# Six gate steps moved to other places in the step list of a fused two-block kernel

**Profiler page.** The page is one execution under the profiler, slowest core; times in us unless marked ns, Lnnn a source line. Parts: engine busy times, 40 slices in busy tenths (PEclk is TensorE's granted clock), DMA queues, the critical chain, the costliest instruction groups (busy, mean ns, idle before and its releaser), DMA issues.

```text
span 1862.9 us, 37886 instructions
## 1 busy us (share of the span) xinstructions
PE 1706.6 (92%) x16822; PEld 919.6 (49%) x16822; DVE 804.7 (43%) x1484; ACT 518.8 (28%) x983; POOL 109.4 (6%) x144
## 2 busy tenths in 40 slices
PE   5999999999989999999999999999999977878896
PEld 3444566454546555556667667544454322323332
DVE  3753144656627466355655555344362221222211
ACT  3810254311127422354453351121231110101010
POOL 0000011010000000100000000000000101010100
PEclk9999989999989999998999999999999999999999
DMA  9221376352110030042222210366469999999997
GB/s 395 81 78 57 130 301 233 152 228 80 45 46 1 23 153 0 18 172 83 77 66 61 71 58 23 115 262 220 193 247 411 416 426 415 422 412 425 417 424 278
DMA packets 48360, 359.25 MB, mean 193 GB/s; under 512 B 8325, under 2 KB 8557, under 8 KB 28736
## 3 DMA queue, kind: packets, MB, share of 16 engines
q1 hardware_dynamic: 35792, 311.51, 41.6%
q0 software_dynamic: 12400, 45.27, 7.3%
HBM read 337.47 MB, written 27.32 MB: 196 GB/s over the span
## 4 chain that ended last, share of the span: by engine, by line
PE 73%; DMA 18%; ACT 4%; DVE 3%; issue 2%; SPq 1%; POOL 0%; ACTq 0%; DVEq 0%; POOLq 0%
PE psum L207 69%; DMA arena<-in_w 18%; PE psum L210 3%; ACT arena L204 3%; DVE arena L154 1%; ACT L204 1%; SPq L143 1%; DVE arena L180 0%; DVE arena L164 0%; DVE arena L172 0%; DVE arena L160 0%; POOL arena L141 0%; DMA arena<-in_tok 0%; DVE arena L168 0%; DVE arena L159 0%
## 5 line engine op out<-in xcount | busy, mean ns | idle before, releaser
L207 PE MATMUL psum<-arena 32*32 32x16 f32 (+12 forms) x16178 | 1629.3, 303 | 144.1 <-DMA arena<-in_w 70.5
L207 PEld LDWEIGHTS psum<-arena 32*32 32x32 f32 (+5 forms) x16178 | 850.1, 133 | 872.0 <-issue 762.2
L204 ACT ACTIVATE arena<-psum 128x512 f32<-128x512 f32 (+5 forms) x334 | 171.4, 513 | 852.3 <-PE psum L207 649.0
L154 DVE TENSOR_TENSOR arena<-arena,psum 128x512 f32<-128x512 f32 (+3 forms) x128 | 64.9, 507 | 408.3 <-PE psum L207 220.3
L154 DVE TENSOR_TENSOR arena<-arena 128x512 f32<-128x512 f32 (+10 forms) x315 | 191.6, 608 | 31.4 <-ACT arena L204 14.6
L204 ACT ACTIVATE arena<-psum,arena 128x128 f32<-128x128 f32 (+3 forms) x221 | 111.7, 505 | 280.5 <-PE psum L210 145.1
L204 ACT ACTIVATE arena<-arena 128x512 f32<-128x512 f32 (+10 forms) x254 | 138.8, 546 | 177.0 <-DVE arena L154 41.9
L154 DVE TENSOR_TENSOR arena<-psum,arena 128x128 f32<-128x128 f32 (+3 forms) x116 | 47.5, 409 | 152.5 <-PE psum L207 139.7
L164 DVE SCALAR_TENSOR_TENSOR arena<-arena 128x512 f32<-128x512 f32 (+7 forms) x162 | 103.5, 639 | 14.3 <-ACT arena L204 8.0
L172 DVE RECIPROCAL arena<-arena 128x1 f32<-128x1 f32 (+4 forms) x71 | 79.0, 1113 | 62.7 <-ACT arena L204 59.0
L210 PE MATMUL psum<-arena 128*128 128x128 f32 x644 | 100.1, 286 | 4.5 <-ACT arena L204 3.2
(11 more groups left out here) (49 smaller groups left out, 177.7 us busy)
## 6 DMA issues: line engine op xcount, KB each, us to landing
arena<-in_w SPq DMA_DIRECT2D x127, 2048.0 KB, 38.2
arena<-in_w SPq DMA_DIRECT2D x48, 256.0 KB, 3.1
arena<-in_w SPq DMA_DIRECT2D x12, 1024.0 KB, 34.8
arena<-kd POOLq DMA_DIRECT2D x28, 256.0 KB, 3.4
gd<-arena SPq DMA_DIRECT2D x24, 256.0 KB, 3.3
arena<-gd SPq DMA_DIRECT2D x24, 256.0 KB, 5.6
arena<-in_w POOLq DMA_DIRECT2D x2, 2048.0 KB, 9.5
kd<-arena POOLq DMA_DIRECT2D x2, 1536.0 KB, 11.5
```

What stands on the lines that cost most here:

```text
L154: return self.ends(self.e.tensor_tensor(out, a, b, op))
L204: return self.ends(self.e.activation(out, a, func, **kw))
L207: return self.ends(self.e.matmul(out, lhs, rhs, start=start, stop=stop))
```

**Old kernel.**

| | before |
|---|---|
| median of 3 runs | 1861.0 us (1854.8 to 1864.82) |
| the profiled execution | 1864.82 us, span 1862.9 us |
| mean granted TensorE clock | 0.969 of full speed |
| TensorE matmul busy | 1706.6 us (92%) |
| VectorE busy | 804.7 us (43%) |
| ScalarE busy | 518.8 us (28%) |
| share of the chain that ended last | PE 73%, DMA 18%, ACT 4%, DVE 3%, issue 2% |

**Task.**

```python
def second_block(...):
    ...
        p_l = modulate(x, norm1_g[l], mod[:, 0], mod[:, 1]) @ w_in[l]
        pool_l, q_l, k_l, v_l, rw_l, gate_l = split_cols(p_l, IN_SPLITS)
        ...
        prep_l = rwkv_prepare(rw_l, *rw_par)
        _, y_l = wkv_bidir(S_c, *prep_l[:6])
        rwo_l = rwkv_output(y_l, prep_l, r_k[l], gn_w[l], gn_b[l])
        mix_l = merge_branches((pool, att_l, rwo_l), gate_l, w_br[l], w_out[l])

def wkv_step(S, inp):
    r, w, k, v, a, b = inp
    sa = jnp.einsum('dbhvk,dbhk->dbhv', S, a)
    S = S * w[..., None, :] + sa[..., None] * b[..., None, :] + v[..., None] * k[..., None, :]
    return S, jnp.einsum('dbhvk,dbhk->dbhv', S, r)

def merge_branches(branches, gates, w_br, w_out):
    g = jax.nn.sigmoid(gates.reshape(B, L, N_BRANCH, D_MODEL))
    merged = g[:, :, 0] * (branches[0] @ w_br[0])
    for n in range(1, N_BRANCH):
        merged = merged + g[:, :, n] * (branches[n] @ w_br[n])
    return merged @ w_out
```

**Patch.** In TENSOR_STEPS six gate steps stand in other places, and in SCALAR_STEPS one gate step stands one place earlier, ahead of `a.021`. The number of gate steps and the order of all other steps are the same. TensorE: one moves from behind `x1.01` to ahead of `gv.001`; one from behind `u1.03` to ahead of `gv.021`; one from ahead of `u2.03` to behind `g2.13`; one from ahead of `kn0.05` to behind `gv.041`; two, behind `x3.05` and behind `gv.150`, move behind `x4.15`, where five then stand in a row ahead of `u4.15` instead of three.

```diff
--- before.py
+++ after.py
@@ -329,19 +329,19 @@
 TENSOR_STEPS = """
 p1.00 p1.10 gate gate gate gate gate g1.00 gate g2.00 gate gate gate g1.10 gv.000 x1.00 a.000 kn0.00 g2.10 gate gate gv.100 u1.00 a.100 x1.10 kn0.10
 kn1.00 u1.10 x2.00 gate p1.01 kn1.10 x2.10 gate p1.11 u2.00 gate x3.00 gate u3.00 gate x4.00 gate u2.10 u4.00 gate x5.00 gate x3.10 u5.00 gate gate
-g1.01 s.000 u3.10 gate m.000 g2.01 gv.001 x4.10 a.001 x1.01 gate u4.10 kn0.01 s.001 u1.01 x5.10 kn1.01 gate u5.10 p1.02 g1.11 s.100 m.001 y.00 g2.11
+g1.01 s.000 u3.10 gate m.000 g2.01 gate gv.001 x4.10 a.001 x1.01 u4.10 kn0.01 s.001 u1.01 x5.10 kn1.01 gate u5.10 p1.02 g1.11 s.100 m.001 y.00 g2.11
 x2.01 gate m.100 gv.010 x1.11 a.010 gv.101 kn0.11 a.101 u1.11 u2.01 kn1.11 gate x3.01 p1.12 u3.01 gate x4.01 gate x2.11 gate s.101 u4.01 u2.11 gate
 m.101 x3.11 y.10 x5.01 gate gv.110 u5.01 a.110 u3.11 gate gate g1.02 s.010 x4.11 gate m.010 g2.02 gate gv.011 u4.11 a.011 x1.02 x5.11 kn0.02 s.011
 gate u5.11 u1.02 kn1.02 g1.12 co.02 s.110 m.011 y.01 g2.12 m.110 x2.02 gate gv.111 gv.020 a.111 a.020 x1.12 kn0.12 s.111 p1.03 u1.12 m.111 y.11 gate
 gv.120 u2.02 a.120 gate x3.02 gate u3.02 kn1.12 co.12 gate x2.12 x4.02 gate p1.13 u4.02 gate u2.12 x5.02 gate x3.12 u5.02 gate g1.03 s.020 u3.12 gate
-m.020 gate g2.03 gate gv.021 x1.03 a.021 x4.12 kn0.03 u1.03 gate s.021 u4.12 kn1.03 co.03 x5.12 x2.03 gate u5.12 p1.04 g1.13 s.120 m.021 y.02 m.120
-x1.13 gv.030 gate u2.03 a.030 u1.13 gv.121 gate a.121 x3.03 g2.13 s.121 gate m.121 y.12 kn0.13 gv.130 kn1.13 a.130 co.13 u3.03 x2.13 gate p1.14 x4.03
+m.020 gate g2.03 gate gate gv.021 x1.03 a.021 x4.12 kn0.03 u1.03 s.021 u4.12 kn1.03 co.03 x5.12 x2.03 gate u5.12 p1.04 g1.13 s.120 m.021 y.02 m.120
+x1.13 gv.030 u2.03 a.030 u1.13 gv.121 gate a.121 x3.03 g2.13 gate s.121 gate m.121 y.12 kn0.13 gv.130 kn1.13 a.130 co.13 u3.03 x2.13 gate p1.14 x4.03
 gate u2.13 u4.03 gate x3.13 x5.03 gate u3.13 u5.03 gate gate gate g1.04 s.030 x4.13 gate m.030 g2.04 gate u4.13 gv.031 x1.04 a.031 x5.13 kn0.04 gate
 u5.13 s.031 u1.04 g1.14 s.130 kn1.04 co.04 gate m.130 x1.14 p1.05 gv.131 u1.14 a.131 m.031 y.03 g2.14 x2.04 gv.040 gate a.040 s.131 kn0.14 kn1.14
 u2.04 gate co.14 m.131 x3.04 y.13 p1.15 u3.04 gv.140 gate a.140 x4.04 x2.14 gate u2.14 u4.04 gate x5.04 gate u5.04 gate gate x3.14 g1.05 u3.14 s.040
-gate m.040 g2.05 gate x4.14 gv.041 u4.14 a.041 x1.05 x5.14 gate kn0.05 s.041 gate u5.14 u1.05 kn1.05 g1.15 s.140 co.05 x2.05 m.041 m.140 g2.15 y.04
-gv.141 x1.15 a.141 kn0.15 gv.050 u1.15 s.141 a.050 kn1.15 gate co.15 x2.15 u2.05 m.141 x3.05 gate u2.15 y.14 x3.15 u3.05 gv.150 gate f.04 a.150 u3.15 x4.05 f.14
-gate x4.15 gate gate gate u4.15 u4.05 f.04 x5.15 f.14 gate u5.15 x5.05 gate s.150 u5.05 gate s.050 m.150 gate gv.151 m.050 a.151 gate gv.051
+gate m.040 g2.05 gate x4.14 gv.041 gate u4.14 a.041 x1.05 x5.14 kn0.05 s.041 gate u5.14 u1.05 kn1.05 g1.15 s.140 co.05 x2.05 m.041 m.140 g2.15 y.04
+gv.141 x1.15 a.141 kn0.15 gv.050 u1.15 s.141 a.050 kn1.15 gate co.15 x2.15 u2.05 m.141 x3.05 u2.15 y.14 x3.15 u3.05 gv.150 f.04 a.150 u3.15 x4.05 f.14
+gate x4.15 gate gate gate gate gate u4.15 u4.05 f.04 x5.15 f.14 gate u5.15 x5.05 gate s.150 u5.05 gate s.050 m.150 gate gv.151 m.050 a.151 gate gv.051
 s.151 a.051 gate s.051 m.151 y.15 end.1 m.051 gate y.05 end.0 gate gate gate
 """
 
@@ -363,7 +363,7 @@
 SCALAR_STEPS = """
 w.00 p1.00 gate p2.00 w.10 p1.10 gate p2.10 gate a.000 kn.00 kn.10 w.01 gate p1.01 p2.01 w.11 p1.11 gate a.100 p2.11 gate s.000 a.001 kn.01 s.001 w.02
 p1.02 s.100 gate a.010 kn.11 p2.02 w.12 p1.12 a.101 gate s.101 p2.12 a.110 gate s.010 a.011 kn.02 s.011 s.110 gate a.111 a.020 s.111 w.03 p1.03 p2.03
-kn.12 a.120 gate w.13 p1.13 p2.13 gate s.020 a.021 gate kn.03 s.021 w.04 p1.04 s.120 y.02 p2.04 a.121 a.030 s.121 gate y.12 kn.13 a.130 w.14 p1.14
+kn.12 a.120 gate w.13 p1.13 p2.13 gate s.020 gate a.021 kn.03 s.021 w.04 p1.04 s.120 y.02 p2.04 a.121 a.030 s.121 gate y.12 kn.13 a.130 w.14 p1.14
 p2.14 gate s.030 gate a.031 kn.04 s.130 s.031 w.05 p1.05 p2.05 a.131 gate a.040 s.131 kn.14 y.03 y.13 w.15 p1.15 p2.15 a.140 gate s.040 gate a.041
 kn.05 s.041 s.140 a.141 kn.15 s.141 a.050 gate f.04 a.150 f.14 gate f.04 f.14 gate s.150 s.050 a.151 s.151 end.1 a.051 gate s.051 end.0 gate
 """
```

**Outcome.** The edit cost 0.52% of the run time.

With the six gate steps moved the kernel takes 1868.76 us (median, 1861.61 to 1879.99), against 1861.27 us before (1849.94 to 1867.69) beside it: a ratio of 1.0052, 95% interval 1.0034 to 1.0069. It is about 7.5 us slower; 1859 us had been forecast.

The account below looks back on a forecast made before the run. TensorE was taken to set the pace where the change acts. The 1.75 us wait behind VectorE plus 0.5 us at the other four moved steps gave 2.3 us of gain, so 1859 us, range 1852 to 1866.

Parts of the forecast that it names:

- at the other four moved steps I see no wait on another engine, so 0 to 1 us of gain: On TensorE, the four moved steps not at the list's end: 0 to 1 us of gain, half a microsecond as estimate.
- the 14.5 us of issue: TensorE from 780 to 1225 us: 14.5 of its 22.7 us idle, which no other engine ends.
- The clock as a side remark: Mean granted clock 0.969; gaps opened or closed may shift a few more microseconds through the clock.
- The wait behind VectorE at the end of the list: Ahead of `u4.15` TensorE idles 1.75 us for a PSUM bank; five gate steps behind `x4.15` remove it, gaining 1.75 us.
- The way to the other side that had been named: All six steps covered waits, each place now idles 1.85 us: 9.4 us more, 1870 us; slower by over 0.5%: 0.06.

**Why the prediction was wrong.**

The forecast was 1859 us, a little faster, and the kernel became slower by 0.52% (0.34 to 0.69%), to 1868.76 us.

- **The main cause.** Taking two gate steps out from between short matmuls, in the fourth chunk of the recurrence (from ahead of `s.021` and from ahead of `u2.03`), opened two stalls in which TensorE waits for its next block of instructions, and its clock was down for longer behind them. These two moves are enough for the whole loss: alone, with the copy on ScalarE that goes with them, they measured 1868.15 us against 1855.98 (ratio 1.0070, 1.0042 to 1.0098), and again 1869.43 against 1859.79 (1.0052, 1.0019 to 1.0085). The stretch of the recurrence around them took 74.8, 77.0 and 75.1 us in the three profiles that have these moves (all six moves, and the two alone twice) and 63.7, 64.1, 67.5 and 69.4 us in the four that have not; the means are 9.5 us apart. Its stalls came to 4.6, 5.3 and 5.3 us against 1.2, 1.5, 2.0 and 2.2 us, and its time at 1.2 GHz to 17.1, 20.5 and 17.1 us against 0, 0, 6.8 and 10.2 us. With the stalls and half of the time at 1.2 GHz taken off, 61.3 to 62.7 us are left in all seven, so of the 9.5 us about 3.3 are stalls and most of the rest is clock, by one profile of each kernel run. In the same stretch, 256 instructions of TensorE, one fetched block, had taken 4.00 and 3.77 us and took 2.1 and 1.9 us once the gate step was gone, and the next block was not there: stalls of 2.0 to 2.7 and 1.4 to 1.5 us. Behind the first of them the clock fell from 2.4 to 1.2 GHz for 10.2 to 13.7 us.
- **The step that failed: "at the other four moved steps I see no wait on another engine, so 0 to 1 us of gain".** No wait on another engine arose there, as said. The cover that was taken away was against "issue". The forecast had set the 14.5 us of issue aside as something that no other engine ends, and treated it as fixed; from the profile before to the one after it went to 17.3 us. The question to ask of such rows was where they stand: in the profile before, 13 of the long gaps between instructions already lay a multiple of 256 apart.
- **The clock as a side remark.** The forecast said that gaps opened or closed may shift a few microseconds through the clock. The mechanism was named but had no term in the sum. With all six moves the lost clock (span times one minus the mean granted clock) was 64.9 us, where the kernel before had 54.3 to 56.2 us beside the experiments. With the two moves of the fourth chunk it rose by 9.4 and by 8.9 us, and executions of one kernel differ by 0.5 to 0.8 us in time for each microsecond of it, so about 4.5 to 7.5 of the 10 to 12 us (by the means of all executions) are clock by that rate, and the two new stalls are another 3.5 to 4.
- **The wait behind VectorE at the end of the list.** The forecast was that the 1.75 us would go with five gate steps behind `x4.15`. They did. But with the two steps at the end moved alone the kernel took 1855.34 us against 1855.98 (ratio 0.9993, 0.9972 to 1.0014), so a gain of 1.75 us is neither shown nor excluded. The trace has both sides: the wait of 1.75 us is gone, and a block left with 2.02 us of work is followed by a new stall of 1.93 us, while two later ones shrink by 0.90 and 1.25 us. The term left out what the places lose that the steps come from.
- **The step at kn0.05** alone cost 0.26% (0.04 to 0.48%): its block went from 3.37 to 2.01 us and the stall behind it from 0.45 to 2.3 us, while the lost clock rose by only 2.0 us. **The step at x1.01** alone gave 1.0018 (0.9995 to 1.0041), nothing that can be told from zero.
- **The way to the other side that had been named**, six places that each idle for the 1.85 us of their step, 1870 us in all, came near in its time but not in its reason: the idling is behind no other engine, three of the six moves (the two at the end of the list and the one at `x1.01`) made no measurable loss, and in the fourth chunk the larger part is the clock.
- **The parts do not add up cleanly.** Alone they sum to +1.1% with an uncertainty of about 0.5%, together they are +0.52%. The reason is open. In one profile with the two moves of the fourth chunk alone, and in the one with the step at `kn0.05` alone, there is a further stall of 2.4 us just ahead of the end of the list, which the profile with all moves lacks. But the second profile with the moves of the fourth chunk alone, of the same kernel, lacks it too, so it comes and goes between executions.

Taking more gate steps away from between the short matmuls (28 of them gathered, nothing else changed) cost 2.66% (2.35 to 2.97%), with lost clock up by 41.6 us and TensorE's waits from 780 to 1225 us, the stage of the recurrence, up by 9.7 us. The Trainium skill ("TensorE: Matmul & The Clock Gate", section A second HAM failure mode: psum-queue depth-cycling) has a kernel whose TensorE idles briefly between groups of matmuls and swings between the two levels for it; this case's traces agree in the main, with all 14 falls of the stage in the profiles before and after, and 60 of 72 in those of the experiments, beginning within 2 us of the end of a stall. Filling the two vacated places with matmuls of the same length adds some 3.7 us of work, and yet the ratio was 1.0029 (0.9999 to 1.0060) when they were dense and 1.0045 (1.0020 to 1.0070) when they used a sixteenth of the array, against 1.0052 with the places left empty. The stalls shrink either way (one profile each), which speaks for the missing time between two blocks as what opens them; whether density matters beyond that is left open, as these intervals overlap.

**What to carry to other kernels.**

In a stage of very short matmuls a long one is cover for two things that no semaphore shows: the next block of instructions, and TensorE's clock. So before moving filler work into a visible wait, look at what it leaves: count TensorE's instructions over the places that it leaves, and where "issue" gaps stand at a fixed spacing of instructions, expect a stall wherever the work between two of them falls to 2 us (here seven of the eight blocks with 1.7 to 2.1 us of work, before and after, were followed by one of 0.9 to 2.0 us). Price an idle microsecond of TensorE with the clock behind it (here two new stalls of together 3.5 to 4 us went with a loss of 10 to 12), and judge a change of half a per cent by its parts alone with many executions, since one pair of profiles differed by 5.5 us before the first changed instruction.

**What had not been expected of the hardware.**

- Stalls of TensorE with no releaser lie a multiple of 256 instructions apart, and end 1.2 to 1.6 us after a 16 KB packet of instructions has landed. Before and after, they stood behind 23 of the 31 blocks with under 3 us of work and behind none of the 89 with over 4.1 us. There were exceptions: one block of 1.66 us had no stall behind it, one of 4.05 us had 1.9 us, and one of 9.2 us, in which TensorE also waited for other engines, had 2.4 us in two profiles and none in others.
- The clock fell from 2.4 to 1.2 GHz at stalls of 0.5 to 2.5 us, and a few times with none near: with the thin matmuls in the vacated places it fell for 3.4 us when TensorE had not stood for as much as 0.1 us in the last 24 us. In the kernel with 28 gate steps gathered, in a stretch without a gate step, the mean granted clock was 0.54 over 22 us in which TensorE was busy for 21.94 us.
